# Solving the triangular systems of a chunked delta rule in groups of 1, 3, 4 and 3 steps, two groups on VectorE and two on GpSimd

**Profiler page.** How to read it: one execution, slowest core, us unless ns; L and a number is a source line. 1 busy time by engine, 2 the same in 40 slices (tenths; PEclk the granted TensorE clock), 3 DMA queues, 4 the chain that set the end, 5 groups by cost and what they waited for, 6 DMA issues and landing times. The chain is left out here.

```text
span 1162.0 us, 18937 instructions; the slowest of 8 cores (1145.0 to 1162.0 us)
## 1 busy us (share of the span) xinstructions
PE 1012.6 (87%) x7186; PEld 886.0 (76%) x7186; DVE 647.0 (56%) x1401; ACT 529.0 (46%) x1111; POOL 221.3 (19%) x344
## 2 busy tenths in 40 slices
PE   2869999999999999979587598878898788999996
PEld 0168889899898988969476487776677548999995
DVE  0059565565555656336078867675558345555544
ACT  1074343443434434154143488877761334434343
POOL 0002202022020220202232183478442000000000
PEclk9889999999999999999798599998899798999998
DMA  8851524515245252443564344311134822544530
GB/s 238 235 171 38 182 67 161 195 56 178 73 164 179 64 177 69 178 152 138 179 222 135 116 146 130 93 55 56 56 109 150 257 105 92 198 182 176 205 127 37
DMA packets 68396, 160.95 MB, mean 139 GB/s; under 512 B 6833, under 2 KB 35409, under 8 KB 63186
## 3 DMA queue, kind: packets, MB, share of 16 engines
q1 hardware_dynamic: 68306, 159.74, 42.6%
HBM read 127.32 MB, written 32.39 MB: 137 GB/s over the span
## 5 line engine op out<-in xcount | busy, mean ns | idle before, releaser
L426 PE MATMUL acc<-h_hi,w_hi_r 128*128 128x256 f32 x640 | 185.2, 289 | 5.6 <-DVE h_lo_r L700 3.6
L426 PE MATMUL acc<-h_hi,w_lo_r 128*128 128x256 f32 x640 | 182.9, 286 | 0.0
L426 PE MATMUL acc<-h_lo_r,w_hi_r 128*128 128x256 f32 x640 | 182.9, 286 | 0.0
L426 PEld LDWEIGHTS acc<-h_hi,w_hi_r 128*128 128x128 f32 x640 | 124.8, 195 | 6.3 <-DVE h_lo_r L700 4.0
L426 PEld LDWEIGHTS acc<-h_lo_r,w_hi_r 128*128 128x128 f32 x640 | 124.7, 195 | 0.0
L426 PEld LDWEIGHTS acc<-h_hi,w_lo_r 128*128 128x128 f32 x640 | 124.6, 195 | 0.0
L433 PE MATMUL acc<-w_hi_r,h_hi 128*128 128x512 f32 (+1 forms) x320 | 114.5, 358 | 0.0
L433 PE MATMUL acc<-w_hi_r,h_lo_r 128*128 128x512 f32 (+1 forms) x320 | 112.9, 353 | 0.0
L433 PE MATMUL acc<-w_lo_r,h_hi 128*128 128x512 f32 (+1 forms) x320 | 112.6, 352 | 0.0
L909 POOL TENSOR_TENSOR sq<-ytmp 128x512 f32<-128x512 f32 x20 | 23.3, 1163 | 454.0 <-ACT ytmp L579 454.0
L2573 PE MATMUL ga<-h_hi,gu_hi 128*128 128x256 f32 x352 | 100.3, 285 | 4.0 <-DVE h_lo_r L2719 4.0
(11 more groups left out here) (310 smaller groups left out, 2259.4 us busy)
## 6 DMA issues: line engine op xcount, KB each, us to landing
records<-recb SPq DMA_DIRECT2D x9, 2832.0 KB, 11.1
gu<-w_gate_up SPq DMA_DIRECT2D x22, 1024.0 KB, 6.3
mod_w<-w_mod_rest SPq DMA_DIRECT2D x128, 128.0 KB, 2.2
rin<-records SPq DMA_DIRECT2D x22, 512.0 KB, 3.7
wd<-w_down SPq DMA_DIRECT2D x22, 512.0 KB, 4.1
xt<-x_chain SPq DMA_DIRECT2D x7, 1024.0 KB, 6.4
w_hi<-w_mod SPq DMA_DIRECT2D x3, 2048.0 KB, 19.7
w_lo<-w_state SPq DMA_DIRECT2D x3, 2048.0 KB, 17.9
```

The source lines that it names most:

```text
L426: mm = pe.matmul(a[:, c * BT:(c + 1) * BT], w[:, k, at], h[:, k, :], start=k == 0 and n == 0, stop=k == KD - 1 and n == 2)
```

**Old kernel.**

| | us |
|---|---|
| time, median of 3 runs (lowest, highest) | 1164.91 (1164.5, 1168.96) |
| the profiled execution, its own time | 1164.13 |
| its span, slowest core (range of the 8 cores) | 1162.0 (1145.0 to 1162.0) |
| TensorE busy | 1012.6 (87%) |
| VectorE busy | 647.0 (56%) |
| ScalarE busy | 529.0 (46%) |
| GpSimd busy | 221.3 (19%) |

**Computes.**

```python
lower = jnp.where(strict, jnp.einsum('bhnid,bhnjd->bhnij', kb, k) * decay, 0.0)
system = lower + jnp.eye(c, dtype=q.dtype)
rhs = jnp.concatenate([v * beta[..., None], kb * jnp.exp(gc)[..., None]], axis=-1)
sol = lax.linalg.triangular_solve(system, rhs, left_side=True, lower=True)
u, w = sol[..., :dv], sol[..., dv:]
...
def step(s, xs):
    u_n, w_n, qd_n, kd_n, qk_n, gl_n = xs
    v_new = u_n - jnp.einsum('bhck,bhkv->bhcv', w_n, s)
    o_n = jnp.einsum('bhck,bhkv->bhcv', qd_n, s) + jnp.einsum('bhij,bhjv->bhiv', qk_n, v_new)
    s = s * gl_n[..., None, None] + jnp.einsum('bhck,bhcv->bhkv', kd_n, v_new)
    return s, o_n
```

**Change tried.** The groups become (0), (1-3), (4-7), (8-10). VectorE solves groups 0 and 1, GpSimd groups 2 and 3, and GpSimd packs every step; no pack is left on ScalarE. The order of the pieces on TensorE, ScalarE and VectorE is written out anew, with the same pieces except for the packs. The arithmetic is the same.

```diff
-GROUPS = [(0, 1, 2), (3, 4, 5), (6, 7, 8), (9, 10)]
+GROUPS = [(0,), (1, 2, 3), (4, 5, 6, 7), (8, 9, 10)]
+BY_DVE = 2
...
             def turn_blocks(g):
 
                 dve.wait_ge(packed, 2 * (GROUPS[g][-1] + 1))
-                if g > 1:
-                    dve.wait_ge(solve_p, SOLVES * (g - 1))
+                if g > BY_DVE:
+                    dve.wait_ge(solve_p, SOLVES * (g - BY_DVE))
...
             def turn_solved(g):
 
+                if g < BY_DVE:
+                    dve.wait_ge(solve_v, SOLVES * (g + 1))
+                else:
+                    dve.wait_ge(solve_p, SOLVES * (g - BY_DVE + 1))
                 if g:
-                    dve.wait_ge(solve_p, SOLVES * g)
                     for d in dirs:
                         dve.wait_ge(inv_done[d], GROUPS[g][0])
                 else:
-                    dve.wait_ge(solve_v, SOLVES)
                     dve.wait_ge(masks_done, 1)
...
-            steps = solve_steps(dve, solve_v, 0, 0)
+            steps = itertools.chain(*[solve_steps(dve, solve_v, g, g) for g in range(BY_DVE)])
...
```

On GpSimd:

```diff
             identity(0)
             pool.wait_ge(solved_one, 1)
-            for n in GROUPS[0]:
+            for n in range(4):
                 both(pack, n)
-            for n in GROUPS[1]:
+            pool.wait_ge(packed, 8)
+            identity(1)
+            pool.wait_ge(solved_one, 2)
+            for n in range(4, AHEAD):
                 both(pack, n)
-            pool.wait_ge(packed, 2 * GROUPS[2][0])
-            identity(1)
-            solve_group(1)
+            pool.wait_ge(packed, 2 * AHEAD)
             identity(2)
+            pool.wait_ge(solved_one, 3)
+            for n in range(AHEAD, 8):
+                both(pack, n)
             solve_group(2)
+            pool.wait_ge(solve_p, SOLVES)
+            for n in range(8, STEPS):
+                both(pack, n)
+            pool.wait_ge(packed, 2 * STEPS)
             identity(3)
             solve_group(3)
```

More of the change, by code:

```diff
@@ L17 @@
+import itertools
 import itertools
@@ L1410, in _ @@
             key_products(1, 1)
+            gates(0, 2)
             update_b(0, 1)
-            gates(0, 2)
+            key_products(0, 2)
+            gate_rows(0, 2)
+            gates(0, 3)
+            gates(1, 2)
             update_b(1, 1)
-            gates(1, 2)
-            gate_rows(0, 2)
-            both(key_products, 2)
             gate_rows(1, 2)
-            gates(0, 3)
-            key_products(0, 3)
-            update_b(1, 2)
+            key_products(1, 2)
+            gates(1, 3)
@@ L1436, in _ @@
[L1436 to L1443, removed]
+            update_b(0, 3)
             level_t4(1, 0)
-            update_b(0, 5)
+            gate_rows(0, 4)
             level_t4(0, 0)
             level_xy4(1, 0)
+            gates(0, 5)
+            level_t5(1, 0)
+            level_xy4(0, 0)
+            key_products(0, 5)
@@ L1455, in _ @@
[L1455 to L1459, removed]
+            update_b(1, 6)
+            update_b(0, 5)
+            level_t4(0, 1)
+            gates(0, 6)
+            level_xy4(0, 1)
+            gate_rows(0, 6)
+            both(state_k, 0)
+            level_t4(1, 1)
+            key_products(0, 6)
+            level_t5(0, 1)
             solve(0, 0)
             update_b(0, 6)
-            update_a(0, 0)
@@ L1463, in _ @@
-            level_xy4(0, 1)
+            level_y5(0, 1)
             solve(1, 0)
             level_xy4(1, 1)
[L1466 to L1469, removed]
+            key_products(0, 7)
+            gates(0, 7)
+            level_t4(0, 2)
+            level_t5(1, 1)
+            gates(1, 7)
+            gate_rows(0, 7)
+            both(update_a, 0)
+            gate_rows(1, 7)
             state_k(0, 1)
-            level_t5(1, 1)
@@ L1472, in _ @@
-            both(gates, 7)
-            level_t4(0, 2)
+            key_products(1, 7)
+            state_k(1, 1)
+            solve(0, 1)
             level_y5(1, 1)
-            gate_rows(1, 7)
-            state_k(1, 1)
             level_xy4(0, 2)
-            key_products(1, 7)
-            key_products(0, 7)
+            level_t4(1, 2)
             solve(1, 1)
[L1481 to L1485, removed]
@@ L1486, in _ @@
-            level_t5(0, 2)
-            level_xy4(1, 2)
+            level_xy4(1, 2)
+            level_t5(0, 2)
+            both(update_a, 1)
+            level_y5(0, 2)
+            level_t5(1, 2)
+            both(key_products, 8)
+            level_t4(0, 3)
+            update_b(1, 7)
+            level_y5(1, 2)
             state_k(0, 2)
-            level_y5(0, 2)
             update_b(0, 7)
-            level_t5(1, 2)
+            level_t4(1, 3)
             solve(0, 2)
-            key_products(0, 8)
+            level_xy4(0, 3)
@@ L1494, in _ @@
+            both(gates, 8)
+            level_t5(0, 3)
+            gate_rows(0, 8)
             update_a(0, 2)
-            update_b(1, 7)
-            key_products(1, 8)
+            level_y5(0, 3)
+            gate_rows(1, 8)
+            level_xy4(1, 3)
+            update_b(0, 8)
             state_k(1, 2)
[L1498 to L1501, removed]
+            level_t5(1, 3)
+            key_products(0, 9)
             solve(1, 2)
-            gate_rows(1, 8)
+            level_y5(1, 3)
@@ L1504, in _ @@
+            update_b(1, 8)
             update_a(1, 2)
-            level_xy4(0, 3)
-            level_t4(1, 3)
+            key_products(1, 9)
+            both(gates, 9)
+            both(gate_rows, 9)
             state_k(0, 3)
[L1508 to L1513, removed]
+            query_products(0, 9)
+            solve(0, 3)
+            query_products(1, 9)
@@ L1514, in _ @@
+            update_a(0, 3)
+            gates(0, 10)
+            state_k(1, 3)
+            gate_rows(0, 10)
+            solve(1, 3)
             level_t4(0, 4)
-            solve(0, 3)
-            both(gates, 9)
-            level_t5(1, 3)
+            key_products(1, 10)
+            update_a(1, 3)
+            gates(1, 10)
+            level_t4(1, 4)
             level_xy4(0, 4)
-            update_a(0, 3)
-            level_y5(1, 3)
+            gate_rows(1, 10)
+            state_k(0, 4)
@@ L1521, in _ @@
+            key_products(0, 10)
             level_t5(0, 4)
-            state_k(1, 3)
-            solve(1, 3)
+            level_xy4(1, 4)
+            both(query_products, 10)
             level_y5(0, 4)
[L1525 to L1530, removed]
+            exponents(0, 9, 0)
             level_t4(0, 5)
@@ L1599, in _ @@
-            both(exponents, 9, 1)
+            exponents(0, 9, 1)
+            level_xy4(0, 9)
             state_k(0, 8)
-            exponents(1, 9, 2)
+            level_t4(1, 9)
+            level_t5(0, 9)
+            solve(0, 8)
+            level_y5(0, 9)
             exponents(0, 9, 2)
-            exponents(1, 10, 0)
+            update_a(0, 8)
             exponents(0, 10, 0)
[L1605 to L1609, removed]
+            exponents(1, 9, 1)
@@ L1622, in _ @@
+            state_k(0, 9)
+            level_xy4(1, 10)
+            level_y5(0, 10)
+            state_q(1, 9)
+            level_t5(1, 10)
             state_q(0, 9)
-            level_xy4(1, 10)
-            level_t5(0, 10)
-            state_q(1, 9)
+            exponents(0, 10, 1)
+            solve(1, 9)
+            exponents(0, 10, 2)
             solve(0, 9)
-            level_t5(1, 10)
-            solve(1, 9)
             level_y5(1, 10)
-            level_y5(0, 10)
-            both(update_a, 9)
+            update_a(1, 9)
@@ L1632, in _ @@
+            update_a(0, 9)
             exponents(1, 10, 1)
+            out_a(1, 9)
             out_a(0, 9)
-            exponents(0, 10, 1)
-            out_a(1, 9)
-            both(scores, 9, 0)
+            scores(1, 9, 0)
+            exponents(1, 10, 2)
+            scores(0, 9, 0)
+            scores(1, 9, 1)
             scores(0, 9, 1)
-            exponents(0, 10, 2)
-            scores(1, 9, 1)
+            scores(1, 9, 2)
             scores(0, 9, 2)
-            exponents(1, 10, 2)
@@ L1642, in _ @@
-            scores(1, 9, 2)
-            both(scores, 9, 3)
+            scores(1, 9, 3)
+            scores(0, 9, 3)
+            out_b(1, 9)
             out_b(0, 9)
+            update_b(1, 9)
             update_b(0, 9)
-            out_b(1, 9)
-            update_b(1, 9)
+            scores(1, 10, 0)
+            scores(1, 10, 1)
             state_k(0, 10)
+            scores(1, 10, 2)
             scores(0, 10, 0)
             scores(0, 10, 1)
+            scores(1, 10, 3)
+            state_q(0, 10)
@@ L1651, in _ @@
+            state_k(1, 10)
             scores(0, 10, 2)
[L1652 to L1656, removed]
             scores(0, 10, 3)
-            solve(0, 10)
-            scores(1, 10, 3)
-            solve(1, 10)
+            state_q(1, 10)
+            both(solve, 10)
             both(out_a, 10)
@@ L1790, in _ @@
             both(exponentials, 1)
-            both(decays, 1)
```

(170 more changed lines are left out.)

427 lines of the change are left out of this document (176 added, 251 removed).

**Outcome.** Slower: a run takes 1.9% more time than it did.

The changed kernel takes 1188.6 us (median of four runs, 1183.85 to 1191.32; a fifth run of 1276.91 us, in which the cores of one die show a granted clock of only 0.79 to 0.81, is left out, and later comparisons leave such runs out too). The ratio to the kernel before is 1.0189, with a 95% interval of 1.0153 to 1.0225: 22 us slower (23.7 by the two medians). I had forecast 1150.

The account below looks back on a forecast made before the run. Mixers' stage taken as bound by VectorE ahead of the recurrence and ScalarE in it. Start 12 to 18 us later, nine steps 153 us for 183, so step 9 comes 15 us earlier: 1150 us, range 1136 to 1165.

Parts of the forecast that it names:

- 15 us on the start: Ahead of the recurrence: the second solve on VectorE makes the recurrence start 12 to 18 us later, at about 684 us.
- 30 us of gain on the steps: In the recurrence: nine steps from step 0's residual to step 9's take 153 us where 183 were.
- The second solve delays the start by 12 to 18 us: Ahead of the recurrence on VectorE: about 28 us of second solve, perhaps half hidden, starts the recurrence 12 to 18 us later.
- the half that I gave it: Ahead of the recurrence: VectorE's idle time hides perhaps half of the second solve's about 28 us.
- ScalarE sets the pace of the steps, and relieving it brings 17 us a step: Recurrence: steps advance at ScalarE's pace, 20.3 us each; earlier spreading and 17 us of packs moved to GpSimd make it 17.
- The group of four comes back in time: Recurrence: GpSimd's solve of four steps starts in step 1 and should end in step 3; no separate size given.
- the last group no longer holds up steps 8 and 9: Recurrence: the last solved group is back during step 6, so steps 8 and 9 don't wait; no separate size given.
- The end of the stage and all behind it stay as they are: From the end of the mixers' stage to the program's end: no change in time.
- The strongest case against: Start delayed by the full 28 us, late four-step group stalls step 4 by 10: 1173 us; slower by over 0.5%: 0.08.

Follow-up runs that it names:

- two edits: Changed kernel with lane 0's step 5 put ahead of lane 1's step 6 on three lists, without and with the second solve's rounds: 1.0191 and 1.0251 of the kernel before.

**Why the prediction was wrong, point by point.**

The main cause of the outcome is the new written order of the pieces ahead of the recurrence. With all 62 rounds of solving left out of the changed kernel it still took 1.0146 times the kernel before (1.007 to 1.0221), and the time from the stage's first memset to the first `v_dec` (VectorE's first result behind a solve of the recurrence; this time is called the front) was 130.1 us where it is 108.6 in the kernel before, although VectorE was busy only 64.67 us in it against 76.61. In the changed kernel it is 137.0 us. So 21.5 of the 28.4 us of delay are there without any solving and are put down to the order; the first solve's rounds add 5.0 (135.1 less 130.1) and the second's 1.9 (137.0 less 135.1). These are figures of the slowest cores; by the median of the eight cores the split of 27.1 us is 17.9, 6.8 and 2.4, with the same result. Compared with equal solving, 31 rounds in each, the new order costs 26.5 us of front (24.7 by the median). The steps from there to the residual of step 9 gave 5.4 back and the rest of the stage 1.8, which leaves 21.1 us in the stage, and the kernel is 22 us slower.

What in the order costs the time is read from the traces and only in part shown by a run. One part is a loop of loads and releases. Each lane has two buffers for its inputs, and a load goes out when TensorE and VectorE have used up the step two back. In the new lists TensorE's update of lane 1's step 1, which frees the buffer of step 3, stands behind the gates of lane 0's step 3. Those wait 5.72 us for their own load in the run without rounds, and 8.81 us in the changed kernel, where the wait is put down to ScalarE's decays. The load of lane 1's step 3 goes out 42.3 us after the memset where it went out at 29.1, and that of lane 0's step 6 at 97.2 where it was 64.4. The solving is not what holds it: without any rounds the load of step 6 still goes out at 92.7. The other part is work moved ahead of the first `v_dec`: TensorE has 584 matmuls in the new front and 509 in the old one. How the 21.5 us divide between the two stays open. Putting the building of step 0's inverse back behind step 5's preparation, with the second solve left out, brought the load of step 6 forward by 10 us and the stage by 3.5, so the loads alone are not the whole of it.

By the terms of the sum, I had put 15 us on the start and 30 us of gain on the steps. The start of the recurrence cost 27.1 and the nine steps gave 4.6, so the larger part of the miss is the pace of the steps.

- **The second solve delays the start by 12 to 18 us.** The first residual came 27.1 us later, and the reason was another. Left out, the second solve gave back 1.9 us of the front and 0.4% of the time (1.0147 against 1.0189). I had treated the part of the lists ahead of the recurrence as VectorE's load plus idle time that a solve may fill, and put no term at all on the rewritten order. In the old order VectorE's load does count: 31 rounds added there cost 20.2 us of stage for about 22 us of operations (18.0 by the median of the cores), so the idle time hides little, and not the half that I gave it. In the new one that load is not the limit. VectorE was busy 106.8 of 137.0 us, and taking 42.2 us of that away shortened the front by 6.9 (9.2 by the median).
- **ScalarE sets the pace of the steps, and relieving it brings 17 us a step.** This was the step of the sum worth 30 us, and it fell. ScalarE went from 22.07 to 14.83 busy us between 675 and 700 us and had only 14.08 between 725 and 750 us, but a step still takes 19.8 us (178.5 for nine) where it took 20.3. With three quarters of ScalarE's packing left out of the kernel before, the ratio was 0.9974 (0.9957 to 0.9991): 3 us. The window from which I took ScalarE's 22.07 showed TensorE at 24.38 of 25 beside it, and the whole of the first three steps says the same. Here they are before and after the change (length, busy us of TensorE, its weight loads, VectorE, ScalarE and GpSimd, clock, DMA):

```profile
669.20:726.85 57.65, 52.61 (x534) 46.84 (x531) 40.57 (x123) 50.20 (x149) 34.47 (x64) 0.97 0.46 136
```

```profile
696.32:753.89 57.57, 55.88 (x565) 50.38 (x563) 45.84 (x138) 42.19 (x134) 39.77 (x74) 1.00 0.46 139
```

  ScalarE lost 8 of its 50 us there and the three steps took the same, with TensorE busy 55.88 of 57.57 us in the changed kernel: there TensorE, which carries the preparation of steps 7 and later beside the recurrence, leaves little room for a faster step. The next two steps took 45.7 us for 44.5, with no engine near full (TensorE 36.07 of 45.72), and some 4 of them are a wait for the group of four. Only the last four gave something, 75.2 us for 80.9. Behind the preparation, from step 5 to 6, a step takes 16.0 us (799.61 to 815.58), but it takes 16.1 and 15.3 from step 0 to 2 as well, amid the preparation; so my 17 us is a pace that single steps reach and not one that all nine can keep. What holds the slow ones is not shown by a run that takes the preparation out.
- **The group of four comes back in time and the last group no longer holds up steps 8 and 9.** GpSimd solved the four from 721.3 us, in step 1, to 761.2, in step 3, and the last group was back at 825.9, in step 6, as forecast. But VectorE waited 1.50 us for the four: with GpSimd's rounds for them left out the step from 3 to 4 took 19.2 us instead of 23.4, and the kernel as a whole took 1.0201 (1.0145 to 1.0258), the same as the changed one. The group's return is worth at most some 4 us. The steps behind the last group didn't become quicker than 17.6 and 21.2 us (836.00, 853.63, 874.79), where they were 18.3 and 22.5.
- **The end of the stage and all behind it stay as they are.** Right, but for 2.8 us: from the residual of step 9 to the stage's last addition it is 44.5 us against 46.3, and 262.4 against 263.4 behind it.
- **The strongest case against, 1173 us from a full 28 us of delay and a late group.** Its delay of 28 us is the size measured, put down to the wrong cause, and it still counted on the 30 us that the steps never gave.

The Trainium skill, Perfetto Trace Analysis, section Identifying the Most-Contended Engine, advises to take the engine with the highest occupancy and to optimise it first, and I read the two stretches by that. Its section Optimization Strategy adds to find the gaps on the engine in question and the semaphore that ends them. In this case occupancy alone misled: in the front the engine that I called full could lose 42.2 us of work for 6.9 us of time, while the gap that held back a load, TensorE's 5.72 us, was on another engine.

**What to carry to other kernels.**

Where lists are written out by hand or by a scheduler, a new order is a change of its own, to be costed apart from the work that is moved: follow the first buffer that is reused, find which piece frees it, and see what that piece now stands behind. Check a supposed cost by leaving it out and also by adding it to the old kernel; here an addition that cost its full 20 us in one order was worth 2 us in the other, and a sum that matched to the microsecond had the wrong cause in it. Choose the milestone so that everything on the path lies before it: two edits brought the first residual forward by up to 14 us, counted from the stage's start, and the kernel not at all.

**What the runs showed of the hardware that I had not expected.**

TensorE can come out of a wait at about half its speed. In the changed kernel without its rounds, the same four matmuls of 128x256 took 1.08 us ahead of a wait of 5.72 us and 2.02 us soon behind it. In the kernel before with 31 more rounds the clock was at its lower level (0.50, 1.2 GHz) for a whole window:

```profile
650.00:675.00 25.00, 8.74 (x64) 6.79 (x64) 23.28 (x68) 9.61 (x29) 5.09 (x10) 0.50 0.01 1
```

TensorE was busy 8.74 of these 25 us; it had been busy 11.94 of the 25 before them, at 0.70. Over the whole front the mean granted clock was 0.79 in the kernel before, 0.76 in the changed one and 0.74 in the run without rounds, on the slowest cores. The 584 matmuls of the last two took 85.74 and 90.99 us, so part of what the removed rounds freed may have gone into slower matmuls; no run separates that.

The solve's two operations a round have sizes from 31 to 256 elements a partition, and the time follows them only in part: 0.20 us for 31 and 0.42 us for 256. The Trainium skill, VectorE: DVE Perf Modes, section The TRN2 errata, states (N + 151) / 0.96 ns for an fp32 `tensor_tensor` add. An estimate by that page over the 62 operations of one solve, 5456 elements for each of the two kinds and its add taken for both, is 21.1 us, of which 9.8 are the fixed part; the solve in the trace of the kernel before took 21.8 us, so the trace agrees. The sizes are the same for every group, so a group of one step costs what a larger one does: in the changed kernel VectorE took 23.3 us for its group of one step and 21.3 us for its group of three, and GpSimd 35.2 us for four steps and 33.9 for three.
